# A hybrid decoder layer on eight cores: first loads, late g products, heads, last products, and an earlier start of the second half's recurrences

### Which function is being tuned?

```python
def _layer(x, ...):
    x = x + 0.5 * _swiglu(_rms(x, g_ffn1), w_ffn1_in, w_ffn1_out)      # D_FF = 2816
    mix, new_state = _mixer(_rms(x, g_mix), ...)
    x = x + mix
    x = x + 0.5 * _swiglu(_rms(x, g_ffn2), w_ffn2_in, w_ffn2_out)
    return x, new_state

def _mixer(h, ...):
    z, xbc, dt, q, k, v, g, gk_lr = _split(h @ w_in, ...)
    # SSD recurrence over conv(xbc), dt, gated with silu(z), group rms
    # GLA recurrence over q, k, v, decay of gk_lr, head rms, gated with silu(g)
    return concat([y, o]) @ w_out, states
# the end: y = rms(x) for prompt and samples; all states are outputs too
```

### What was edited?

The list of units is changed at five places. First loads: the second x tile is loaded in two halves without waiting for the first; weight slot 1 waits for slot 0 instead of the sixth piece of x; the first norm's scaling is all on DVE. Late products: between the projections of half 0 and FFN1 of half 1, g of chunks 4 to 7 is put off instead of z and g of chunks 6 and 7, z of chunks 4 to 7 comes last in the projections, and all norms of half 1's first FFN take their squares into the scratch sqm. Heads: FFN2 of half 0 does five blocks of its first tile before the second, not four. Last products: the final norm has eight more output buffers to draw on. Recurrences: those of half 1 are merged with WO of half 0 and FFN2 of half 0, and not with FFN2 alone.

```diff
--- before.py
+++ after.py
@@ -176,20 +176,22 @@
 
 
 def pooled(j, h, ti):
-    if (j, h) == (0, 0) or (j, h, ti) in ((2, 0, 1), (2, 1, 2)):
+    if (j, h) == (0, 0):
+        return (), ()
+    if (j, h, ti) in ((2, 0, 1), (2, 1, 2)):
         return (2, 5, 7), (0, 1, 2, 3)
     if (j, h, ti) in ((1, 0, 1), (1, 1, 2)):
         return (2, 5), (4, 5)
     if (j, h) == (0, 1):
-        return ((5,), (3,)) if ti == 2 else ((), ())
+        return (), ()
     return (2, 5, 7), (4, 5, 6, 7)
 
 
 def pooled_end(h, ti):
     if h == 1 and ti in (1, 3):
-        return (1, 3, 5, 7), (4, 5, 6, 7)
+        return (1, 3, 5, 7), (4, 5, 6, 7) if ti == 1 else (10, 11, 14, 15)
     if ti == 4:
-        return (1, 4), (4, 6)
+        return (1, 4), (12, 13)
     return (), ()
 
 
@@ -231,7 +233,7 @@
     return out
 
 
-HEAD = [4, 4]
+HEAD = {(0, 0): 4, (0, 1): 4, (1, 0): 5, (1, 1): 4}
 
 
 def ffn_units(f, h, norms, last, end=None):
@@ -243,10 +245,10 @@
         ms = list(range(m0, m0 + G))
         if g == 0:
             for ti in range(nt):
-                fa = [(k, f, h, g, m, ti) for m in ms[:HEAD[h]] for k in ("FA", "FU")]
+                fa = [(k, f, h, g, m, ti) for m in ms[:HEAD[f, h]] for k in ("FA", "FU")]
                 n = norms(ti)
                 out += ahead(fa, n, 4) if n and n[0][0] == "NS" else weave(fa, n)
-            ms = ms[HEAD[h]:]
+            ms = ms[HEAD[f, h]:]
         for m in ms:
             for ti in range(nt):
                 out += [("FA", f, h, g, m, ti), ("FU", f, h, g, m, ti)]
@@ -264,7 +266,7 @@
 
 
 
-LATER = [("TM", 0, w, c) for w in "zg" for c in (6, 7)]
+LATER = [("TM", 0, "g", c) for c in (4, 5, 6, 7)]
 FIRST_LOADS = [("LD" + w, 0) for w in ("a", "qkb", "xc", "v", "z", "g")] + [("LS", q) for q in range(3)]
 
 
@@ -288,7 +290,7 @@
 
     xb = [(cc, ti) for cc in range(8) for ti in range(nt)]
     zg = [("TM", h, w, c) for w in "zg" for c in CHUNKS[h]]
-    late = [u for u in zg if nxt and 4 <= u[3] < 6]
+    late = [u for u in zg if nxt and u[2] == "z" and u[3] >= 4]
     other = [("QK", h, b, ti) for b in (2, 3) for ti in range(nt)] + [u for u in zg if u not in late and u not in LATER]
     done = 0
     n = len(xb)
@@ -401,15 +403,15 @@
     o += ffn_units(0, 0, lambda ti: norm(0, 0, ti + 1) if ti + 1 < nA else [], lambda ti: norm(1, 0, ti))
     o.insert(o.index(("N1", 1, 0, 0)) + 1, ("AX",))
     o += proj_units(0, lambda ti: norm(1, 0, nA - 1) if ti == 0 else [], norm(0, 1, 0) + norm(0, 1, 1)[:2])
-    u = ffn_units(0, 1, lambda ti: norm(0, 1, 1)[2:] if ti == 0 else norm(0, 1, 2) if ti == 1 else [], lambda ti: norm(1, 1, ti))
-    k = max(j for j, x in enumerate(u) if x[0] in ("FA", "FU") and x[5] == 0 and x[4] < HEAD[1]) + 1
-    u = weave(u[:k], LATER) + FIRST_LOADS + u[k:]
+    u = ffn_units(0, 1, lambda ti: norm(0, 1, 2)[2:] if ti == 1 else [], lambda ti: norm(1, 1, ti))
+    k = 2 * HEAD[0, 1]
+    head = weave(u[2:4] + LATER[2:] + u[4:k], norm(0, 1, 1)[2:])
+    u = u[:2] + LATER[:2] + norm(0, 1, 2)[:1] + head + norm(0, 1, 2)[1:2] + FIRST_LOADS + u[k:]
     pu = proj_units(1, lambda ti: norm(1, 1, nB - 1) if ti == 0 else [], [])
     k = pu.index(("XH", 1, 0, 0))
     o += merge(u + pu[:k], rec_slots(0, 9)) + pu[k:]
     o += [("LD" + w, CHUNKS[1][0]) for w in ("a", "qkb", "xc", "z", "v", "g")]
-    o += wo_units(0, lambda ti: norm(2, 0, ti))
-    u = ffn_units(1, 0, lambda ti: norm(2, 0, nA - 1) if ti == 0 else [], none)
+    u = wo_units(0, lambda ti: norm(2, 0, ti)) + ffn_units(1, 0, lambda ti: norm(2, 0, nA - 1) if ti == 0 else [], none)
     o += merge(u, rec_slots(1, 8))
     o += wo_units(1, lambda ti: norm(2, 1, ti))
     fin = lambda h, ti: [("YS", h, ti), ("Y1", h, ti)] + [("Y2", h, ti, kc) for kc in range(8)]
@@ -474,7 +476,7 @@
 
         self.states = {}
         last = {}
-        self.stores = [0] * NOB
+        self.stores = [0] * 16
         slot_of, first_use, last_use = {}, {}, {}
         self.kinds = {}
         xread = [0] * 9
@@ -521,7 +523,7 @@
                 h, ti = u[-2:]
                 i["xr"] = [self.xready.get((h, ti, d), 0) for d in range(8)]
                 i["y1"] = y1pe
-                i["sqm"] = self.at[("N1", 0, 1, 0)]["pe"] + 1 if u == ("NS", 0, 1, 1) else 0
+                i["sqm"] = self.at[("N1", 0, 1, ti - 1)]["pe"] + 1 if u[:3] == ("NS", 0, 1) and ti > 0 else 0
                 i["xfree"] = max(xread[b] for b in cols_of(h, ti))
                 i["sq"], i["pooled"] = [], {}
                 kcs, bufs = pooled(*u[1:]) if k == "NS" else pooled_end(*u[1:])
@@ -807,6 +809,7 @@
         dtA = v3(dtAf, 9)
         t12 = sb("t12", 1024)
         t1, t2 = t12[:, 0:512], t12[:, 512:1024]
+        buf += [t1, t2, zs, gs, bca[:, 0:512], bca[:, 512:1024]]
         dec = sb("dec", 1024, BF16)
         decv = v3(dec, 8)
         xs = sb("xs", 512, BF16)
@@ -858,7 +861,7 @@
                  "ldxc ldqkb ldz ldg lda ldv R gtm decT xsm xsb scT xdt xdtw t2 dST yi yx stm t1 ST STb tz "
                  "ssq ms2 rs2 mty bp eq ek sm qt kt ktm ktc attm attT SGb dSG om sgm SGn ssq4 ms4 rs4 mtg mtm mix "
                  "decG z0 qz0 cm qm bm km sbc gbc syx som supd sgu sdec sadd gadd gmul zero outs").split()
-        names += ["x%d" % i for i in range(1, 5)] + ["xk%d" % i for i in range(8)] + ["w%d" % i for i in range(NR)] + ["ob%d" % i for i in range(NOB)]
+        names += ["x1a"] + ["x%d" % i for i in range(1, 5)] + ["xk%d" % i for i in range(8)] + ["w%d" % i for i in range(NR)] + ["ob%d" % i for i in range(16)]
         names += ["%s%s%d" % (a, b, i) for a in ("ls", "os") for b in "SG" for i in range(NSB)]
         sem = {n: es.enter_context(nc.semaphore("s_" + n)) for n in names}
 
@@ -883,7 +886,7 @@
         xsem = {(0, 0): "x0", (0, 1): "x1", (1, 0): "x2", (1, 1): "x3", (1, 2): "x4"}
 
         rowS = [r[:, 0:176].rearrange("p (s t) -> p s t", s=16) for r in row]
-        N1F = P.at[("N1", 0, 1, 1)]
+        N1F = P.at[("N1", 0, 1, 2)]
         WOE = [P.at[("WO", h, 7, NTILE[h] - 1)]["end"] for h in range(2)]
 
         def last_stores(at, b):
@@ -918,7 +921,7 @@
                 def N1(i, j, h, ti):
                     t0, n, gsl, xsl = xtile(h, ti)
                     at.wait_ge("onesb", 1)
-                    sums(i, (lambda kc: sqm[:, kc, 0:n]) if (j, h) == (0, 1) and ti < 2 else (lambda kc: X[:, kc, xsl]), n)
+                    sums(i, (lambda kc: sqm[:, kc, 0:n]) if (j, h) == (0, 1) else (lambda kc: X[:, kc, xsl]), n)
 
                 def Y1(i, h, ti):
                     n = xtile(h, ti)[1]
@@ -1160,7 +1163,7 @@
                 def squares(i, h, ti, dst, gcol):
                     t0, n, gsl, xsl = xtile(h, ti)
                     for kc in range(8):
-                        at.wait_ge("xk%d" % kc if (h, ti) == (0, 0) else xsem[(h, min(ti, NTILE[h] - 1))], 16)
+                        at.wait_ge("xk%d" % kc if (h, ti) == (0, 0) else "x1a" if (h, ti) == (0, 1) and kc < 4 else xsem[(h, min(ti, NTILE[h] - 1))], 16)
                         at.wait_ge("dv", i["xr"][kc])
                         act(dst(kc), xT[:, kc, gsl], AF.Square).then_inc(sem["ac"], 1)
                         if kc in i["pooled"]:
@@ -1172,7 +1175,7 @@
 
                 def NS(i, j, h, ti):
                     t0, n, gsl, xsl = xtile(h, ti)
-                    if (j, h) == (0, 1) and ti < 2:
+                    if (j, h) == (0, 1):
                         at.wait_ge("pe", i["sqm"])
                         squares(i, h, ti, lambda kc: sqm[:, kc, 0:n], (PV_G1, PV_GM, PV_G2)[j])
                     else:
@@ -1680,7 +1683,7 @@
                     if s >= NR:
                         at.wait_ge("pe", P.slot_rel[P.prev[s]])
                     elif s == 1:
-                        at.wait_ge("xk5", 16)
+                        at.wait_ge("w0", 16)
                     elif s == 4:
                         at.wait_ge("x1", 16)
                     e.dma_start(out=slotv(s)[:, 0:cols], in_=wst_d[src, :, 0:cols]).then_inc(sem["w%d" % P.place[s]], 16)
@@ -1947,10 +1950,11 @@
                         e.dma_start(out=cst, in_=consts_d).then_inc(sem["consts"], 16)
                         e.dma_start(out=wgk2[0:16, :], in_=wgk2_d).then_inc(sem["wgk"], 16)
                         e.dma_start(out=ch, in_=sconv_d.rearrange("p (k s) -> p k s", k=8)).then_inc(sem["conv"], 16)
+                    c = xtile(h, ti)[2]
                     if (h, ti) == (0, 1):
-                        at.wait_ge("xk7", 16)
-                    if (h, ti) != (0, 0):
-                        c = xtile(h, ti)[2]
+                        e.dma_start(out=xT[:, 0:4, c], in_=xv[:, 0:4, c]).then_inc(sem["x1a"], 16)
+                        e.dma_start(out=xT[:, 4:8, c], in_=xv[:, 4:8, c]).then_inc(sem["x1"], 16)
+                    elif (h, ti) != (0, 0):
                         e.dma_start(out=xT[:, :, c], in_=xv[:, :, c]).then_inc(sem[n], 16)
                 dense = dict(Y2=Y2, GA=GA, AT=AT, QK=QK, XF=XF, TM=TM, XT=XT)
```

(2 more changed lines are left out.)

### Where does the old version spend its time?

The page is one execution under the profiler, slowest core; times in us unless marked ns, Lnnn a source line. Parts: engine busy times, 40 slices in busy tenths (PEclk is TensorE's granted clock), DMA queues, the critical chain, the costliest instruction groups (busy, mean ns, idle before and its releaser), DMA issues.

```text
span 1481.7 us, 25365 instructions; the slowest of 8 cores (1468.2 to 1481.7 us)
## 1 busy us (share of the span) xinstructions
PE 1366.2 (92%) x7789; PEld 721.7 (49%) x7789; DVE 864.0 (58%) x1606; ACT 543.3 (37%) x1270; POOL 391.7 (26%) x519
## 2 busy tenths in 40 slices
PE   3699999899779999999889998999999999999994
PEld 1244444344346566666445433444444555665663
DVE  1343454547548667677855646767577554454655
ACT  2401011568343233434657553332433432103024
POOL 2100000201134344444510434444444220000002
PEclk9799999999899999999999998999999999999998
DMA  7844534466478855574465764756663333534513
GB/s 170 211 75 79 85 55 73 71 159 153 123 170 199 205 128 118 109 150 101 84 148 154 176 121 88 156 116 125 121 143 74 70 69 57 111 74 81 118 40 129
DMA packets 107938, 173.62 MB, mean 117 GB/s; under 512 B 26376, under 2 KB 63264, under 8 KB 107808
## 3 DMA queue, kind: packets, MB, share of 16 engines
q0 software_dynamic: 26784, 86.16, 35.7%
q1 hardware_dynamic: 81024, 85.84, 18.6%
HBM read 219.95 MB, written 38.16 MB: 174 GB/s over the span
## 4 chain that ended last, share of the span: by engine, by line
PE 74%; DVE 8%; DMA 6%; ACT 5%; issue 5%; POOL 1%; SPq 1%; DVEq 0%; ACTq 0%; POOLq 0%
PE pd L900 71%; PE pr L900 2%; DMA b_x<-xT 2%; DVE b_xn L1416 2%; DVE b_buf L1416 1%; ACT b_buf L1158 1%; DVE b_x L1416 1%; DMA b_buf<-st_ssd 1%; DMA b_qkb<-qkb_t 1%; ACT L1158 1%; DVE b_gT L1416 1%; DMA xc_t<-b_buf 1%; DVE b_xdt L1413 1%; DMA qkb_t<-b_buf 1%; ACT b_dec L1158 1%
## 5 line engine op out<-in xcount | busy, mean ns | idle before, releaser
L900 PE MATMUL pd<-b_xn,b_ring 128*128 128x384 bf16 (+2 forms) x4040 | 785.6, 352 | 43.4 <-DVE b_xn L1416 27.3
L900 PEld LDWEIGHTS pd<-b_xn,b_ring 128*128 128x128 bf16 (+1 forms) x4040 | 395.2, 99 | 405.0 <-issue 79.3
L1158 ACT ACTIVATE b_buf<-pd 128x384 f32<-128x384 f32 (+1 forms) x274 | 147.4, 539 | 535.6 <-PE pd L900 518.6
L900 PE MATMUL pd<-b_gT,b_ring 128*128 128x384 bf16 (+2 forms) x1800 | 337.8, 345 | 5.9 <-DVE b_x L1416 3.2
L1416 DVE SCALAR_TENSOR_TENSOR b_buf<-b_buf,pd 128x384 f32<-128x384 f32 (+1 forms) x220 | 133.4, 606 | 327.6 <-ACT b_buf L1158 327.5
L1686 POOL DMA_DIRECT2D b_ring<-wst x186 | 104.7, 563 | 680.4 <-PE pd L900 629.8
L900 PEld LDWEIGHTS pd<-b_gT,b_ring 128*128 128x128 bf16 x1800 | 173.2, 98 | 154.5 <-issue 12.9
L1416 DVE SCALAR_TENSOR_TENSOR b_x<-pd,b_x 128x384 f32<-128x384 f32 (+2 forms) x328 | 190.9, 596 | 78.2 <-PE pd L900 77.2
L1413 DVE TENSOR_TENSOR b_gT<-b_buf,pd 128x384 bf16<-128x384 f32 (+1 forms) x220 | 133.2, 606 | 41.8 <-PE pd L900 33.5
L900 PE MATMUL pd<-b_ring,b_xn 128*128 128x512 bf16 x408 | 95.7, 382 | 0.5 <-DVE b_x L1416 0.5
L1416 DVE SCALAR_TENSOR_TENSOR b_xn<-b_x,b_pv,b_rstd 128x384 bf16<-128x384 f32 (+1 forms) x85 | 76.9, 927 | 25.3 <-ACT b_rstd L1158 24.3
(11 more groups left out here) (146 smaller groups left out, 1079.3 us busy)
## 6 DMA issues: line engine op xcount, KB each, us to landing
b_ring<-wst POOLq DMA_DIRECT2D x120, 512.0 KB, 6.8
b_ring<-wst POOLq DMA_DIRECT2D x32, 384.0 KB, 5.1
b_ring<-wst POOLq DMA_DIRECT2D x32, 320.0 KB, 5.2
zg_t<-b_buf SPq DMA_DIRECT2D x34, 256.0 KB, 3.7
b_bca<-acum_t SPq DMA_DIRECT2D x17, 512.0 KB, 6.5
b_qkb<-qkb_t SPq DMA_DIRECT2D x17, 384.0 KB, 6.1
b_x<-xT SPq DMA_DIRECT2D x3, 1536.0 KB, 17.1
b_xc<-xc_t SPq DMA_DIRECT2D x17, 256.0 KB, 4.3
```

Of the source, the lines that this page charges most:

```text
L900: return e.matmul(out, lhsT=lhsT, rhs=rhs, start=start, stop=stop)
L1158: return e.activation(out=out, in_=in_, func=func, **kw)
```

### How fast was the old version?

| what | number |
|---|---|
| time, median of 3 | 1480.57 us (1480.56 to 1482.66) |
| the profiled execution: time, span of its slowest core | 1483.24 us, 1481.7 us |
| TensorE (PE) busy | 1366.2 us, 92% of the span |
| VectorE (DVE), ScalarE (ACT), GpSimd (POOL) busy | 864.0, 543.3, 391.7 us |
| PE's waits for ACT b_xn, DVE b_buf, DVE b_xn, 0 to 50 us | 14.8, 11.2, 5.4 us |
| PE's waits for DMA b_ring and DVE b_xn, 400 to 450 us | 7.4, 6.0 us |
| PE's waits for DVE b_xn, 840 to 915 us | 7.8 us |
| PE busy, 920 to 1160 us (FFN2 of half 0 with recurrences) | 228.6 of 240 us |
| PE busy, 1440 to 1482 us | 22.1 of 42 us |

### What did the forecast say?

The prediction took TensorE, 92% busy, to bound the kernel, so only its waits and the lower clock after them could move. Start 6, late products 10, recurrences -3 and end 3 made 16 us gained: 1465 us, range 1454 to 1477.

### Did it help?

Change in run time: -1.7%.

The changed kernel takes 0.9834 of the time of the kernel before, 95% interval 0.9811 to 0.9858: with 1481.4 us for the kernel before, that is 1456.8 us, 24.6 us less. The executions that count are 1455.76 and 1458.12 us; the others had one die at a clock of 0.83 to 0.89, and are left out. The profiled execution took 1455.76 us, with a span of 1454.2 us on its slowest core, core 4.

A forecast was written before the change was run, and what follows sets the result against it.

The forecast's parts named there:

- First loads: At the start: second x tile lands some 3 us sooner, three ScalarE copies go; 6 us gained.
- Late products: Near 395 us: four free ring slots instead of two shorten the weight-load wait, some norm waits stay; 10 us gained.
- Early recurrences: Output projection of half 0 and FFN2 behind it: new xc wait against shorter later waits; net 3 us lost.
- the wait for chunk 8's xc load: Chunk 8's first step, behind four output projection products: TensorE stands about 10 us, with some clock lost.
- What the early recurrences give back: Waits of 880 to 920 us shrink by perhaps half; less of the 11 us idle between 920 and 1160 remains.
- End: Last stores: output buffers no longer wait for stores, 1.7 us each on the chain; 3 us gained.
- The clock: TensorE's lower clock after waits can move too; at 400 to 440 us, 8.9 us idle and clock 0.84, worth 6 us.
- The strongest way to the other side: xc wait costs 10 us plus 5 of clock, recurrences gain nothing, start and late products return only 8: 1488 us.

### Why the prediction held in its range, and where its steps missed

It said 1465 us (1454 to 1477), 16 us gained; the kernel takes 1456.8, 24.6 us less. The main cause of the outcome is that waits of TensorE were shortened at four separate places, and that the gains add: put into the kernel before one at a time, the late products with their norm gave 9.3 us, the output buffers 8.1, the first loads 5.6 and the early recurrences 3.1. The longer head of FFN2 was not run alone; the four ratios multiply to 0.982 against 0.9834 measured, so nothing is left for it to explain.

- **First loads, 6 us expected.** Right in size and cause. The second x tile was waited for by ScalarE's squares, behind which the first activations stand. With the loads changed alone the kernel took 0.9962 of the time, 5.6 us less, and the wait of TensorE that ends with VectorE's b_buf fell from 11.7 to 4.4 us. The tile lands 5.1 us sooner, where 3 had been expected.
- **Late products, 10 us expected.** The size was right (9.3 us alone), the reason half right, so that the size owes something to luck. The step said that four free weight slots in place of two take the wait for a weight load away, and with it the lost clock, and counted the norm only as a wait that stays. The weights' wait does go. But with the order of the products changed alone, and the norm left as it was, the time stayed (1.0011 of before), and TensorE waited 10.1 us for the norm's scaling, against 8.9 before. With the norm moved ahead alone it stayed too (0.9990): TensorE waited 7.1 to 9.4 us for the weights, and some 30 us later 5.9 to 7.9 us more in one piece, behind ScalarE's wait of 6.7 to 8.6 us for the q and k of the first chunk. Only both changes together gain; the norm's wait is then 5.2 us and ScalarE's at most 2.2.
- **Early recurrences, 3 us lost expected.** Wrong: 3.1 us gained with this part alone. The step that failed is the wait for chunk 8's xc load, put at 10 us and some clock behind it. TensorE waits 2.0 to 4.8 us there on the eight cores of the changed kernel. Three readings were off. The step that needs the load stands behind eight products of the output projection, 14 us after its first, and not behind four. The first product starts at 840.6 us, not at 844.7, which is only where the view that was read begins. With these two alone the wait would have been 7 us on that core (the load issued at 857.6 and landed at 861.7, the step ready at 854.6). And the load goes out sooner: 11.2 to 13.1 us after the first product, where it was 14.5 to 17.0. It waits for the projections' stores to land, which they do up to 12.6 us after that product in place of 16.4, on the slowest cores; and the third of the weight loads there, issued 2.9 us after the product before, is now issued at 18.2, since a step of chunk 8 that waits 12.7 us for its decays stands in front of it on GpSimd. That this load was what held the stores is argued from the order, not shown by a run.
- **What the early recurrences give back** had no sum of its own, only parts: half of the waits near FFN2's start, by the longer head, and some of the 11 us idle behind them. The first part did not come: in the 70 us behind the output projection TensorE is idle 11.1 us with the early start alone, against 8.8 before. The second gave nearly everything: behind those 70 us the idle time falls from 10.7 to 1.1 us. The room between the steps does it. Spread over the output projection too, the steps have 606 thousand columns of product work for 75 steps, 8.1 thousand each, where they had 541 thousand, 7.2 thousand each. With the same early start but the old pace the last 200 us have 9.2 us idle again, against 9.3 before and 2.4 with the wide pace, and the kernel takes 9.0 us more than before.
- **End, 3 us expected.** The mechanism was half right and the size wrong: 8.1 us alone. The prediction counted only the two stores that the chain of waits shows, 3.7 us. What the buffers held up was ScalarE: 10.6 us in five waits of its copies for output stores, and behind them the squares that TensorE needs. The Trainium skill, page Perfetto Trace Analysis, section Tensor Engine Instruction, says that ScalarE, VectorE and GpSimd are strictly first in, first out; the trace agrees, since with other buffers for the copies alone TensorE's wait for those squares fell from 5.3 to 1.0 us, and 3.9 us of the gain came before the last down product.
- **The clock.** That a shorter wait also gives clock back was right: in the 40 us from 400 the granted clock rose from 0.84 to 0.96 of the 2.4 GHz level, and in the whole stretch of the late products the loss fell from 11.1 to 5.1 us. The Trainium skill, page TensorE: Matmul & The Clock Gate, Part 1, tells of a throttled 1.2 GHz state that work releases; mean clocks of 0.84 and 0.96, between the two levels, in stretches with 8.9 and 5.4 us idle agree with it.
- **The strongest way to the other side,** 1488 us, by a wait for xc that costs 15 us with its clock and recurrences that give nothing back, did not happen. Its sum leaves out the 3 us counted for the end; with them it gives 1485. A loss was near all the same: with the start of the recurrences four products later (and two empty steps more, at nearly the same pace) the kernel took 1.0083 of the time.

The misses do not cancel: the recurrences and the end both came out better than counted, by 6 and 5 us, which is why the time lies below the forecast and still inside its range.

### What carries over to other kernels?

When a wait is taken away, look for what is late next: here a weight load and, 30 us further on, a norm's scaling each held TensorE for some 8 us, and removing the cause of either one alone gained nothing. Judge a chain of steps laid between products by the product work that falls on one step, not only by where it begins: 12% more of it took away most of TensorE's idle time in the last 200 us, and paid for a new wait of 2 to 6 us and the clock lost behind it. Read an in-order engine's own waits where output buffers run out; the chain of waits showed 3.7 us of stores where ScalarE had waited 10.6. And look at what else stands behind a step that waits for a load on each engine: on ScalarE it can be the squares of the next norm.

### What was not expected of the hardware?

The clock can make a badly placed idle time dearer than its length. In the 70 us behind the output projection, 15.6 us idle went with 10.2 us of lost clock where the recurrences began four products later, and 11.1 with 5.1 where they began at once. And a later start is not a milder one: the kernel that took away TensorE's wait for xc was 15 us slower than the one that kept it (1.0083 against 0.9979 of the kernel before). The loads came no sooner: ScalarE stood 16.3 us in front of chunk 8's first step, which waited for the chunk's decays, with the squares of the next norm behind it, and TensorE then waited 6.3 us for those squares.
